# New issue orders for five engines, and a separate slot for the sample tile's keys and values

**Trace summary.** One profiled execution on the slowest core, in us unless ns is written; L12 is line 12 of the kernel. 1 busy time (PEld: TensorE's weight loads), 2 busy tenths in 40 slices (PEclk: granted clock), 3 DMA queues, 4 the chain that ended last, 5 costly groups with the idle time before them and its releaser, 6 DMA issues.

```text
span 949.4 us, 33952 instructions; the slowest of 8 cores (928.5 to 949.4 us)
## 1 busy us (share of the span) xinstructions
PE 877.9 (92%) x12992; PEld 623.4 (66%) x12992; DVE 664.3 (70%) x1265; ACT 588.2 (62%) x1175; POOL 253.0 (27%) x435
## 2 busy tenths in 40 slices
...
GB/s 273 293 281 261 213 139 162 135 107 105 104 128 141 120 113 128 95 130 135 155 162 103 126 113 131 120 100 141 128 95 112 144 103 112 173 130 155 102 84 103
DMA packets 271152, 134.22 MB, mean 141 GB/s; under 512 B 249360, under 2 KB 257808, under 8 KB 267792
## 3 DMA queue, kind: packets, MB, share of 16 engines
...
## 4 chain that ended last, share of the span: by engine, by line
PE 54%; DMA 18%; DVE 9%; issue 7%; ACT 6%; SPq 2%; POOL 2%; DVEq 0%; ACTq 0%; POOLq 0%
PE bk L435 23%; PE bk L531 7%; PE bk L430 7%; DMA PT<-Pe 6%; PE bk L521 4%; PE bk L518 4%; DMA late<-late 4%; PE scores L470 3%; DMA xr<-xa 3%; PE pv L498 3%; ACT Pe L655 2%; DMA ya<-xr 2%; DVE nm L835 2%; PE scores L478 2%; PE bk L541 2%
## 5 line engine op out<-in xcount | busy, mean ns | idle before, releaser
L435 PE MATMUL bk<-xsT,Win 128*128 128x128 bf16 x6336 | 380.1, 220 | 12.8 <-issue 7.7
L435 PEld LDWEIGHTS bk<-xsT,Win 128*128 128x128 bf16 x6336 | 361.4, 98 | 29.4 <-issue 16.8
L655 ACT ACTIVATE Pe<-scores,nm 128x640 bf16<-128x640 f32 (+4 forms) x264 | 199.7, 758 | 132.2 <-DVE nm L835 119.0
L835 DVE TENSOR_REDUCE nm<-scores 128x1 f32<-128x640 f32 (+4 forms) x264 | 200.3, 777 | 69.7 <-PE scores L478 67.8
L531 PE MATMUL bk<-Wg,late 128*128 128x512 bf16 x528 | 126.6, 386 | 7.8 <-DMA late<-late 7.8
L430 PE MATMUL bk<-Win,xsT 128*128 128x512 bf16 x528 | 124.1, 379 | 2.1 <-DVE st L854 1.0
L983 POOL TENSOR_TENSOR xr<-xr,gt 128x512 f32<-128x512 f32 x66 | 85.7, 1302 | 146.5 <-DVE gt L879 146.4
L946 POOL TENSOR_TENSOR st<-st,cst 128x1 f32<-128x1 f32 x99 | 23.4, 236 | 332.1 <-ACT late L661 150.4
L531 PEld LDWEIGHTS bk<-Wg,late 128*128 128x128 bf16 x528 | 49.1, 99 | 64.6 <-issue 13.6
L430 PEld LDWEIGHTS bk<-Win,xsT 128*128 128x128 bf16 x528 | 48.5, 98 | 54.7 <-issue 2.9
L521 PE MATMUL bk<-Wout,yaT 128*128 128x512 bf16 x264 | 69.5, 387 | 6.0 <-DMA yaT<-yb 6.0
...
## 6 DMA issues: line engine op xcount, KB each, us to landing
...
```

What stands on the lines that cost most here:

```text
L435: i = T_.matmul(bank[:, 128 * j:128 * j + 128], lhsT=Win[:, d, f:f + 128], rhs=X[:, d, :], start=(d == 0), stop=(d == 7), skip_group_check ...
L655: S_.activation(out=Pe[:, j % 2, lo // 128:5, e, :], in_=scores_ps[:, e, lo:640].rearrange("p (b k) -> p b k", k=128), func=AF.Exp, bias=n ...
L835: V_.tensor_reduce(out=nm[:, n % 2, h:h + 1], in_=scores_ps[:, e, keys_from(n):640], axis=mybir.AxisListType.X, op=ALU.max, negate=True).t ...
```

**Timings so far.**

| what | before |
|---|---|
| time, median of 3 runs | 941.33 us (941.07 to 943.34) |
| the profiled execution: time, span | 950.39 us, 949.4 us |
| spans of the 8 cores | 928.5 to 949.4 us |
| TensorE busy | 877.9 us (92%) |
| VectorE, ScalarE, GpSimd busy | 664.3, 588.2, 253.0 us |
| chain that ended last | TensorE 54%, DMA 18%, VectorE 9%, issue 7%, ScalarE 6% |

**Task.**

```python
z = rmsnorm(x) @ w_in                 # columns h, b, c, z_conv | q, k, v, z_att, 512 each
u = c * h
y_c = b * dwconv3_causal(u) * silu(z_conv)
y_a = band_attention(q, k, v, own 64-row chunk + 8 earlier ones, rel_bias) * silu(z_att)
x = x + concat(rmsnorm(y_c), rmsnorm(y_a)) @ w_out
x = x + sigmoid(rmsnorm(x) @ w_ple_gate) * (p @ w_ple_proj)
y = rmsnorm(x)
# the sample rows attend to 512 cached keys and values and to their own 32
```

**Modification.** All five lists are replaced. In the new ones the stretches of tiles 9 to 12 and 18 to 25 repeat one pattern, in which the unit of tile n + 1 stands where that of tile n stood one period before. The first tiles, the tiles round the sample tile and the last tiles have orders of their own. The sample tile's keys and values get a seventh slot, and the waits for earlier readers of a slot follow from that. The scratch of GpSimd's DMAs is halved from 4096 to 2048. PACE is 0, so the wait that it guards in `load` is not made. The lines of the lists below are those round tile 24, of the beginning, the sample tile and the end.

```diff
--- before.py
+++ after.py
@@ -46,6 +46,7 @@
 
 
 LOADER = "SP"
+PACE = 0
 WARM = 16
 KEPT = [SAMPLE, NT - 4, NT - 3, NT - 2, NT - 1]
 
@@ -64,13 +65,15 @@
     return KEPT.index(n)
 
 
+def slot(n):
+
+    return RING if n == SAMPLE else ordinal(n) % RING
+
+
 def earlier_reader(n):
 
-    if n == SAMPLE + 1:
-        return SAMPLE
-    if ordinal(n) < RING:
-        return None
-    return n - 3 if n == SAMPLE + 2 else n - 2
+    p = ordinal(n) - 2
+    return None if n == SAMPLE or p < RING - 2 else p if p < SAMPLE else p + 1
 
 
 def tenant(c):
@@ -92,114 +95,114 @@
 
 
 PE_ORDER = order("""
-    X_0 X_1 X_2 Pq_0 Pq_1 X_3 Pq_2 Pk_0 Pk_1 S_0 Pq_3 S_0.1 Pk_2 S_0.2 Pk_3 Pv_0 Pv_1 V_0 V_0.1 S_0.3 Pv_2 S_1 Pv_3 Ph_0 V_0.2 V_0.3 S_1.1 Ph_1 S_1.2 Pc_0 Pc_1 Ph_2 Pa_0 S_1.3 Pa_1 Pc_2 V_1 V_1.1
...
-    g_14.1 p_14 V_16 p_14.1 Pb_17 Pa_17 Pq_17 S_16.2 wo_15 wo_15.1 st_16 S_16.3 Pk_17 Pk_18 Ph_18 Pc_18 V_16.1 S_17 Pq_18 g_15 p_15 g_15.1 p_15.1 Pb_18 S_17.1 Ph_19 Pc_19 V_16.2 Pv_17 S_17.2
...
-    Pq_25 Pk_25 Pc_25 S_24.2 Pv_25 Pz_24 Pa_25 V_24 Pb_25 S_24.3 g_22 wo_23 wo_23.1 S_25 g_22.1 p_22 V_24.1 p_22.1 Pz_25 Pq_26 st_24 V_24.2 V_24.3 S_25.1 Ph_26 Pc_26 st_25 Pa_26 S_25.2 g_23 Pk_26
...
-    Pa_32 Pb_32 Pz_32 V_32.2 V_32.3 g_29.1 p_29 wo_31 st_32 wo_31.1 p_29.1 g_30 wo_32 wo_32.1 p_30 g_30.1 p_30.1 g_31 p_31 g_31.1 p_31.1 g_32 p_32 g_32.1 p_32.1
+    X_0 X_1 X_2 Pq_0 Pq_1 Pk_0 X_3 Pq_2 S_0 Pq_3 Pk_1 S_0.1 Pv_0 S_0.2 Pv_1 Ph_0 Ph_1 Pc_0 S_0.3 V_0 Pk_2 Pc_1 V_0.1 S_1 Ph_2 Pc_2 Pa_0 Pa_1 V_0.2 S_1.1 V_0.3 Pa_2 Ph_3 S_1.2 Pb_0 V_1 Pz_0 Pk_3
...
+    p_14 wo_15 S_16.2 wo_15.1 Pb_16 V_16.1 Pz_16 Ph_17 Pc_17 p_14.1 Pa_17 S_16.3 Pk_17 Pb_17 Pv_17 Pz_17 S_17 g_15 V_16.2 st_16 V_16.3 p_15 g_15.1 S_17.1 Ph_18 p_15.1 Pk_18 Pq_18 S_17.2 V_17 wo_16
...
+    Pa_23 S_23 Pb_23 Pv_23 V_22.2 V_22.3 Pz_23 Pq_24 g_21 S_23.1 p_21 Pk_24 g_21.1 p_21.1 S_23.2 V_23 Ph_24 wo_22 S_23.3 wo_22.1 V_23.1 st_23 Pc_24 Pa_24 S_24 Pb_24 Pv_24 V_23.2 V_23.3 Pz_24 Pq_25
+    g_22 S_24.1 p_22 Pk_25 g_22.1 p_22.1 S_24.2 V_24 Ph_25 wo_23 S_24.3 wo_23.1 V_24.1 st_24 Pc_25 Pa_25 S_25 Pb_25 Pv_25 V_24.2 V_24.3 Pz_25 Pq_26 g_23 S_25.1 p_23 Pk_26 g_23.1 V_25 S_25.2 st_25
...
+    p_29 V_32.1 Pa_32 Pz_32 g_29.1 p_29.1 V_32.2 V_32.3 wo_31 st_32 wo_31.1 g_30 p_30 g_30.1 p_30.1 wo_32 wo_32.1 g_31 g_31.1 p_31 p_31.1 g_32 p_32 g_32.1 p_32.1
 ACT_ORDER = order("""
...
-    e_24.7 t_22 sqc_24 e_25 t_22.1 sqm_23 z_25 e_25.1 q_26 sqf_22 sqc_25 scm_23 h_26 e_25.2 e_25.3 a_26 sqa_24 e_25.4 e_25.5 t_23 k_26 e_25.6 e_25.7 t_23.1 sqx_27 scx_27 sqf_23 e_26 e_26.1 e_26.2
...
+    scx_25 e_23.2 e_23.3 k_24 t_21.1 e_23.4 e_23.5 h_24 sqf_21 e_23.6 e_23.7 sqm_22 a_24 scm_22 e_24 z_24 sqa_23 e_24.1 q_25 sqx_26 sqc_24 t_22 scx_26 e_24.2 e_24.3 k_25 t_22.1 e_24.4 e_24.5 h_25
...
 DVE_ORDER = order("""
...
-    sz_24 b_25 sa_25 m_24.6 m_24.7 m1_23 m_25 m1_23.1 gm_22 m_25.1 gm_22.1 sz_25 m_25.2 m_25.3 rd_24 y_24 u_26 fin_22 m_25.4 rd_25 sa_26 m_25.5 ys_24 gm_23 m_25.6 m_25.7 taps_26 gm_23.1 m_26 m1_24
...
+    sz_23 ys_22 m_23.2 m_23.3 gm_21 gm_21.1 m_23.4 m_23.5 m1_22 m_23.6 m_23.7 fin_21 m1_22.1 rd_23 u_24 taps_24 m_24 sa_24 b_24 v_24 y_23 m_24.1 sz_24 ys_23 m_24.2 m_24.3 gm_22 gm_22.1 m_24.4
...
 POOL_ORDER = order("""
...
-    hist_24 rm_22 rx_26 hist_25 pT_23 gx_22 gx_22.1 rm_23 rf_22 pT_24 rr_24 gx_23 hist_26 rx_27 gx_23.1 rf_23 rm_24 rr_25 hist_27 rx_28 gx_24 pT_26 gx_24.1 rr_26 rf_24 pT_25 rm_25 rx_29 rm_26
...
+    rf_21 rm_22 hist_24 rr_23 rx_26 gx_22 pT_24 gx_22.1 rf_22 rm_23 hist_25 rr_24 rx_27 gx_23 gx_23.1 pT_25 rf_23 hist_26 rm_24 rr_25 rx_28 hist_27 pT_26 gx_24 gx_24.1 rm_25 rr_26 rf_24 gx_25
...
 SP_ORDER = order("""
-    x_0 x_2 x_1 L_0 L_1 x_3 L_2 L_3 rel_0 L_4 L_5 L_6 L_7 TQ_0 TQ_0.1 L_8 L_9 TQ_0.2 TQ_0.3 L_10 L_11 TQ_1 TQ_1.1 L_12 L_13 L_14 L_15 TQ_1.2 TQ_1.3 x_4 L_16 TQ_2 L_17 TQ_2.1 Tx_4 L_18 L_19 L_20
...
-    TQ_24 TQ_24.1 Ty_23 ystore_21 Tm_22 x_26 TQ_24.2 Tx_26 TQ_24.3 vo_16 TQ_25 Tm_23 ystore_22 TQ_25.1 Ty_24 x_27 TQ_25.2 TQ_25.3 Tx_27 TQ_26 ystore_23 TQ_26.1 x_28 Tm_24 Tx_28 TQ_26.2 Ty_25
...
+    L_0 x_0 x_1 rel_0 x_2 L_1 L_2 L_3 x_3 L_4 L_5 L_6 L_7 L_8 L_9 TQ_0 L_10 TQ_0.1 L_11 L_12 TQ_0.2 L_13 TQ_0.3 L_14 L_15 TQ_1 x_4 L_16 L_17 TQ_1.1 L_18 L_20 L_19 Tx_4 TQ_1.2 Ty_0 L_21 TQ_1.3 L_22
...
+    ystore_21 Tm_22 x_26 TQ_24 Ty_23 TQ_24.1 Tx_26 TQ_24.2 TQ_24.3 ystore_22 Tm_23 x_27 TQ_25 co_16 Ty_24 Tx_27 TQ_25.1 TQ_25.2 TQ_25.3 ystore_23 TQ_26 Tm_24 TQ_26.1 x_28 TQ_26.2 Ty_25 TQ_26.3
...
 TURNED = ("P", "st", "wo", "g", "p")
@@ -236,7 +239,7 @@
 
 
 def build_program():
-    nc = bass.Bass("TRN2", target_bir_lowering=False, dynamic_dma_scratch_size=4096)
+    nc = bass.Bass("TRN2", target_bir_lowering=False, dynamic_dma_scratch_size=2048)
     di = lambda n, s: nc.dram_tensor(n, s, F32, kind="ExternalInput").ap()
     do = lambda n, s: nc.dram_tensor(n, s, F32, kind="ExternalOutput").ap()
     xa = di("xa", [NT * 128, 1024]); pa = di("pa", [NT, 128, 256])
@@ -254,8 +257,8 @@
         Wg = sbt("Wg", [128, 8, 1024], BF16)
         Wp = sbt("Wp", [128, 2, 1024], BF16)
         T = sbt("T", [128, 4, 2, 192], BF16)
-        KT = sbt("KT", [128, 4, RING * 128], BF16)
-        V = sbt("V", [128, RING, 512], BF16)
+        KT = sbt("KT", [128, 4, (RING + 1) * 128], BF16)
+        V = sbt("V", [128, RING + 1, 512], BF16)
         KC = sbt("KC", [128, 2, 2048], BF16)
         VC = sbt("VC", [128, 2, 2048], BF16)
         QT = sbt("QT", [128, XT, 4, 128], BF16)
@@ -363,6 +366,8 @@
 
             if tenant(c) is not None:
                 wait_weights(E, NW - CHUNK_OF[::-1].index(tenant(c)))
+            if c >= PACE > 0:
+                E.wait_ge(s_wst[PLACE[c - PACE]], 16 * PLACE[:c - PACE + 1].count(PLACE[c - PACE]))
             E.e.dma_start(out=place_of(c), in_=wa[128 * c:128 * c + 128, :]).then_inc(s_wst[PLACE[c]], 16)
 
         def landing(i):
@@ -449,7 +454,7 @@
                 Q = QT[:, n % XT, j, :]
                 if n == SAMPLE:
                     PE.wait_ge(s_ck[j % 2], 64 * (j // 2 + 1))
-                    own = 128 * (ordinal(n) % RING)
+                    own = 128 * slot(n)
                     for s in range(4):
                         for e in range(2):
                             q = Q[64 * e:64 * e + 64, 32 * s:32 * s + 32]
@@ -491,7 +496,7 @@
                             for s in range(4):
                                 T_.matmul(pv_ps[32 * s:32 * s + 32, c:c + 64], lhsT=PT[:, j % 2, t, e, 32 * s:32 * s + 32], rhs=VC[:, j % 2, 512 * s + 128 * t + 64 * e:512 * s + 128 * t + 64 * e + 64],
                                           start=(t == 0), stop=False, skip_group_check=True, tile_position=(0, 32 * s))
-                        i = T_.matmul(pv_ps[:, c:c + 64], lhsT=PT[:, j % 2, 4, e, :], rhs=V[:, ordinal(n) % RING, c:c + 64], start=False, stop=True, skip_group_check=True)
+                        i = T_.matmul(pv_ps[:, c:c + 64], lhsT=PT[:, j % 2, 4, e, :], rhs=V[:, RING, c:c + 64], start=False, stop=True, skip_group_check=True)
                     else:
                         b0 = keys_from(n) // 128
                         for b in range(b0, 5):
@@ -603,7 +608,7 @@
                 if earlier_reader(n) is not None:
                     ACT.wait_ge(s_S, 4 * earlier_reader(n) + 4)
                 bank = bank_of(("P", n, "k"))
-                c = 128 * (ordinal(n) % RING)
+                c = 128 * slot(n)
                 S_.copy(out=KT[:, :, c:c + 128], in_=bank[:].rearrange("p (j t) -> p j t", t=128)).then_inc(s_k, 1)
                 if keeps(n):
                     ACT.wait_ge(s_vo, 16 * kv_index(n))
@@ -769,7 +774,7 @@
                 DVE.wait_ge(s_P["v"], n + 1)
                 if earlier_reader(n) is not None:
                     DVE.wait_ge(s_PV, 4 * earlier_reader(n) + 4)
-                V_.tensor_copy(out=V[:, ordinal(n) % RING, :], in_=bank_of(("P", n, "v"))[:]).then_inc(s_v, 1)
+                V_.tensor_copy(out=V[:, slot(n), :], in_=bank_of(("P", n, "v"))[:]).then_inc(s_v, 1)
 
             def silu_a(n):
                 DVE.wait_ge(s_ta, n + 1)
```

More of the change, by code:

```diff
@@ new lines @@
+    S_1.3 Pb_1 V_1.1 st_0 Pz_1 Pc_3 Pb_2 S_2 Pv_2 st_1 Ph_4 V_1.2 wo_0 S_2.1 Pa_3 V_1.3 wo_0.1 S_2.2 Pz_2 Pc_4 Pv_3 S_2.3 V_2 Pb_3 Pb_4 wo_1 V_2.1 wo_1.1 Pz_3 S_3 g_0 V_2.2 V_2.3 p_0 g_0.1 st_2
+    p_0.1 S_3.1 Pq_4 Pk_4 g_1 S_3.2 V_3 g_1.1 p_1 p_1.1 S_3.3 st_3 wo_2 V_3.1 wo_2.1 S_4 Pv_4 V_3.2 Pa_4 V_3.3 Pz_4 S_4.1 Ph_5 Pc_5 Pk_5 g_2 g_2.1 p_2 V_4 st_4 S_4.2 p_2.1 V_4.1 Pq_5 Pv_5 S_4.3
+    wo_3 wo_3.1 Pb_5 V_4.2 Pa_5 S_5 Pz_5 Ph_6 Pq_6 V_4.3 Pv_6 S_5.1 g_3 p_3 V_5 g_3.1 p_3.1 Pk_6 S_5.2 wo_4 wo_4.1 S_5.3 V_5.1 Pc_6 Pb_6 S_6 Pq_7 Pk_7 V_5.2 Ph_7 st_5 V_5.3 g_4 p_4 g_4.1 p_4.1
@@ new lines @@
+    S_6.1 Pc_7 Pb_7 Pa_6 Pa_7 S_6.2 V_6 V_6.1 wo_5 Pz_6 S_6.3 wo_5.1 Pv_7 S_7 Pz_7 V_6.2 st_6 Pq_8 V_6.3 Pk_8 S_7.1 Ph_8 g_5 p_5 g_5.1 p_5.1 S_7.2 wo_6 wo_6.1 S_7.3 V_7 V_7.1 st_7 Pc_8 Pa_8 S_8
```

(61 more changed lines are left out.)

108 lines of the change are left out of this document (23 added, 85 removed).

**Effect.** The kernel now needs 2.7% less time.

The changed kernel took 916.08 us (median of 4 runs, 913.46 to 918.72) against 941.2 us (939.55 to 943.34) for the kernel before in the same runs: a ratio of 0.9732, 95% interval 0.9697 to 0.9767. All ratios here are of fast runs alone, while the medians given for the experiments include a few slow ones, without which the kernel before took about 948 us on their chips.

A forecast was written before the change was run, and what follows sets the result against it. TensorE was taken to bound the kernel, so only idle time could move: 941.3 us less 4 (-3 periodic order, -1 own slot, 0 ramp, scratch nothing) gives about 937; predicted 937.5 us, range 929 to 949 us.

The forecast's parts named there:

- TensorE bounds the kernel: From 120 to 900 us TensorE is busy 55 to 60 us of every 60, leaving only a few per cent idle.
- the 877.9 us of its work stay: Over the whole kernel, TensorE's busy time stays at 877.9 us because no matmul is added or removed.
- a third of the waits for transposed operands: In the periodic order, about 11 of 33 tiles, at most 7 us of 8.5 + 7.8 + 6.0 us can go.
- half of that third comes off (-3 us): In the periodic tiles, half of the at most 7 us of transposed-operand waits was counted as gain: -3 us.
- the scores' wait for the exponential (6.9 us) stays: In the periodic tiles, scores stay close behind scores, two or three larger units between, so this 6.9 us wait remains.
- the first tiles give nothing (0 us): The first 120 us, 27.5 us idle, wait for weights to land and be cast; reordering them was taken as 0.
- The wait for the cast rows: In the ramp, products' wait for the first casts and xsb could go 2 us either way; taken as 0.
- the own slot brings 1 us: Around the sample's tile, two waits are freed where 480 to 540 us holds 5.0 us idle: -1 us.
- the strongest way to lose: A late wait costs 0.5 us in each of 11 periodic tiles, the end 3 us: about 949 us; slower 0.30.

**Why the prediction was wrong.**

**The main cause.** The kernel got faster by 25 us because the new orders take idle time from TensorE, over the whole kernel and in no single place. Idle time fell from 71.5 to 42.3 us on the slowest cores of the profiled executions, and in the mean of the cores with a complete record from 66 to 43 us. With the five old lists put back, and the sample tile's slot and the halved scratch left as changed, the kernel took the time of the kernel before (ratio 0.9999, 0.9963 to 1.0036). The lag is the time at which TensorE ends a unit, less the usual time of all its work up to there. By it the gain splits into 4 to 9 us before tile 9 (9 against one run on another chip, 4 to 7 against runs on the same chips), about 9 us from there to tile 19 and about 11 us behind. With the old orders put back in one of the three parts and the new ones elsewhere, the ratio to the kernel before was 0.9882 (before tile 9), 0.9896 (tiles 9 to 19) and 0.9825 (from tile 19 on), where the changed kernel has 0.9732. Of each of the first two, some 9 us by the lag arise only at the seam where the old orders go over to the new ones.

**That TensorE bounds the kernel, and that the 877.9 us of its work stay: right but for 7.8 us.** The matmuls are the same. Its busy time fell all the same, to 870.1 us. On the slowest cores TensorE was busy at the lower of its two clock levels for 22.2 us before and 16.7 us after, which at half the speed is 2.8 of the 7.8 us. The rest is not traced to a cause; between its first and last matmul TensorE stood still 71 times before and 29 times after, and a matmul beside a pause overlaps with fewer others (in the projections of the kernel before a matmul takes 220 ns in the mean and adds 380.1 / 6336 us, or 60 ns, to the busy time), which may be the rest.

**That a third of the waits for transposed operands is open to change, and half of that third comes off (-3 us): the step that failed most.** It counted only the tiles whose order repeats and took the other lists for as good as before, though all five lists are replaced from end to end. The waits for the transposed probabilities, the gate's input and the attention output were 8.5 + 7.8 + 6.0 = 22.3 us and became 5.6 + 2.8 + 3.3 = 11.7 us: 10.6 us off, where at most 7 was thought possible (in the mean of all cores 19.4 us became 9.7). It also halved what an order without these waits brings, with nothing measured behind the half. (The tiles it names, 9 to 12 and 18 to 25, are 12 and not 11, which would have made the third 8 us.) From 540 to 840 us TensorE was idle 8.0 us before and not at all after. The slowest core of the kernel before, then of the changed one (length, busy us of TensorE, weight load, VectorE, ScalarE and GpSimd, then TensorE's granted clock, DMA share, GB/s):

```profile
540.00:840.00 300.00, 292.03 (x4422) 207.88 (x4410) 215.03 (x394) 195.66 (x394) 79.85 (x137) 0.99 0.69 123
```

```profile
540.00:840.00 300.00, 300.00 (x4608) 216.20 (x4601) 222.25 (x425) 200.81 (x406) 75.59 (x136) 1.00 0.69 128
```

**That the scores' wait for the exponential (6.9 us) stays: wrong.** It became 1.1 us (in the mean of all cores 4.0 us became 1.0). The argument was how few units TensorE has between two scores. But that wait also hangs on when VectorE and ScalarE come to the maximum and the exponential in their own lists, and these were reordered with it. This is the likely reason and was not tested by itself. That TensorE's list is not all that matters was seen when six waiting units of TensorE's list were moved one to three places back, in the kernel with old orders from tile 19: 932.5 us against 929.2 (ratios 0.9834 and 0.9825), and summed waits of 12.4 us against 12.1. The waits went over to other units and other engines' results.

**That the first tiles give nothing (0 us): wrong by 4 to 9 us.** The prediction took the first 120 us as one stretch that waits for the weights. Of the first 60 us that held: TensorE is busy 43.81 us before and 43.59 after. From 60 to 120 us it is busy 48.74 us before and 54.73 after. The wait for the cast rows, which was to change by 2 us at most, grew by 3.4 (3.6 to 7.0 us). The prediction left out what stood as "issue" in TensorE's waits, time in which it waited for nothing that the profile shows: on the slowest core 7.7 us in four pieces of up to 4.4 us, all before 125 us. All eight cores had such stalls, 3.6 to 8.1 us each (6.2 on average, pieces over 0.4 us), and no core of the changed kernel had one. They came back in the kernel with old orders up to tile 9 (5.5 us) and with all orders old (6.9), and in no kernel with the new orders up to tile 9. On core 0 of the kernel before, the stall and what follows it:

```profile
122.30 0.19 PE L478 MATMUL scores<-T,both 64*64 64x64 bf16 x1 [3.80 <-issue]
122.75 4.44 PE L531 MATMUL bk<-Wg,late 128*128 128x512 bf16 x12 [0.26 <-issue]
```

```profile
q1 hardware_dynamic: 3199, 4.19, 99.7%
q14 instruction: 1, 0.01, 0.3%
```

```profile
q1 hardware_dynamic: 4496, 2.13, 71.8%
q0 software_dynamic: 288, 0.13, 17.5%
q8 instruction: 2, 0.03, 0.8%
q14 instruction: 2, 0.02, 0.5%
```

Before, no q8 packet starts in these 16.5 us; one starts at 119.8 us and TensorE goes on 2.5 us later. After, two start in the same stretch. The other stalls have the same form: of the 27 over 0.4 us on the eight cores of the kernel before, 26 ended 2.2 to 3.4 us (one 4.7) after the start of a q8 packet, and they stand at the same few instructions on every core. What in the old order delays the packets stays open: with weight loads held to two in flight the stalls took 4.8 us a core against 6.9, and came at the same places, but the DMA share was as high as without (0.98 and 1.05 from 0 to 60 and from 60 to 120 us), so a full DMA load as the cause is neither shown nor ruled out.

**That the own slot brings 1 us: too small to be seen.** With it alone the ratio was 0.9999, within 0.36% (3.4 us) either way. The idle time between 480 and 540 us that was to pay for it (5.0 us) did fall to 0.5 us, but mostly by the orders: in the mean of all cores it was 4.3 us before, 3.3 us with the slot and the old orders, and 0.4 us in the changed kernel.

**That the strongest way to lose was a late wait that recurs in each period.** The mechanism didn't occur: on the slowest core the stretches with the repeated pattern have next to no idle time (0.3 us from 240 to 420 us, none from 540 to 840 us). A pattern that fits costs nothing in any period, as surely as one that doesn't costs in each.
